# Selected-block attention of a two-block transformer: another slab order, query slabs between the groups, four compressed heads per transpose and value matmul

**Profile.** The page is one execution under the profiler, slowest core; times in us unless marked ns, Lnnn a source line. Parts: engine busy times, 40 slices in busy tenths (PEclk is TensorE's granted clock), DMA queues, the critical chain, the costliest instruction groups (busy, mean ns, idle before and its releaser), DMA issues.

```text
span 2383.3 us, 42250 instructions
## 1 busy us (share of the span) xinstructions
PE 2248.0 (94%) x17761; PEld 2183.6 (92%) x17775; DVE 1543.7 (65%) x2069; ACT 954.3 (40%) x1208; POOL 103.0 (4%) x54
## 2 busy tenths in 40 slices
PE   7999869999999999999999998889999999979998
PEld 6999768999999998899999997779999998969998
DVE  6777764777777545665456558967557556576555
ACT  3334333433533444443344343134435334434433
POOL 0000000000000000000000003700000000000000
PEclk9999888999999987999999999999999999999999
DMA  7776431777576341045535542214454443322552
GB/s 317 300 282 262 173 118 66 297 298 285 229 283 265 142 176 54 1 171 216 178 141 188 182 161 104 89 71 162 177 191 154 182 178 122 142 89 102 193 181 88
DMA packets 52942, 417.61 MB, mean 175 GB/s; under 512 B 5872, under 2 KB 6000, under 8 KB 6768
## 3 DMA queue, kind: packets, MB, share of 16 engines
q1 hardware_dynamic: 52848, 416.27, 46.9%
HBM read 415.20 MB, written 1.05 MB: 175 GB/s over the span
## 4 chain that ended last, share of the span: by engine, by line
PE 79%; DVE 13%; ACT 3%; issue 2%; DMA 2%; POOL 1%; SPq 0%; DVEq 0%; ACTq 0%
PE AB L261 15%; PE AB L263 15%; PE AB L262 15%; PE Y L261 8%; PE Y L262 8%; PE Y L263 8%; DVE lo L1474 4%; DVE qT L2074 2%; ACT hi L1071 2%; PE Y L786 2%; PE M L576 2%; DMA raw<-slabs 1%; PE M L529 1%; PE N L819 1%; PE Y L801 1%
## 5 line engine op out<-in xcount | busy, mean ns | idle before, releaser
L1474 DVE TENSOR_TENSOR lo<-raw,hi 128x2048 fp32r<-128x2048 f32 x322 | 748.4, 2327 | 519.6 <-ACT hi L1071 519.3
L261 PE MATMUL AB<-h_hi,hi 128*128 128x256 f32 x3072 | 876.9, 285 | 11.9 <-DVE ada_raw L2084 5.8
L262 PE MATMUL AB<-h_lo,hi 128*128 128x256 f32 x3072 | 871.1, 284 | 0.0
L263 PE MATMUL AB<-h_hi,lo 128*128 128x256 f32 x3072 | 871.0, 284 | 0.0
L1071 ACT ACTIVATE hi<-raw 128x2048 fp32r<-128x2048 f32 x322 | 613.6, 1908 | 531.1 <-PE Y L263 285.5
L261 PEld LDWEIGHTS AB<-h_hi,hi 128*128 128x128 f32 x3072 | 591.6, 193 | 16.1 <-DVE ada_raw L2084 6.8
L262 PEld LDWEIGHTS AB<-h_lo,hi 128*128 128x128 f32 x3072 | 591.6, 193 | 0.1
L263 PEld LDWEIGHTS AB<-h_hi,lo 128*128 128x128 f32 x3072 | 591.4, 192 | 0.0
L261 PE MATMUL Y<-g_hi,hi 128*128 128x256 f32 x1280 | 362.2, 283 | 0.0
L262 PE MATMUL Y<-g_lo,hi 128*128 128x256 f32 x1280 | 362.2, 283 | 0.0
L263 PE MATMUL Y<-g_hi,lo 128*128 128x256 f32 x1280 | 362.2, 283 | 0.0
(11 more groups left out here) (309 smaller groups left out, 2348.5 us busy)
## 6 DMA issues: line engine op xcount, KB each, us to landing
raw<-slabs SPq DMA_DIRECT2D x322, 1024.0 KB, 4.8
ada_raw<-ada SPq DMA_DIRECT2D x35, 2048.0 KB, 7.8
kT<-ada SPq DMA_DIRECT2D x1, 1024.0 KB, 10.2
vt<-ada SPq DMA_DIRECT2D x1, 1024.0 KB, 12.2
x<-x_t SPq DMA_DIRECT2D x1, 1024.0 KB, 14.2
out_t<-x SPq DMA_DIRECT2D x4, 256.0 KB, 2.3
vec<-vectors SPq DMA_DIRECT2D x1, 462.0 KB, 3.7
hf<-constants SPq DMA_DIRECT2D x1, 401.0 KB, 14.4
```

Of the source, the lines that this page charges most:

```text
L261: nc.tensor.matmul(out_, w_hi, r_hi, start=start, stop=False, **kw)
L262: nc.tensor.matmul(out_, w_hi, r_lo, start=False, stop=False, **kw)
L263: return nc.tensor.matmul(out_, w_lo, r_hi, start=False, stop=stop, **kw)
L1474: nc.vector.tensor_tensor(lo[slot][:, :], raw[slot][:, :], hi[slot][:, :].bitcast(F32), ALU.subtract).then_inc(lo_done[slot], 1)
```

**Old kernel.**

| quantity | value |
|---|---|
| time, median of 3 | 2388.68 us (2374.8, 2389.15, 2388.68) |
| profiled execution: its own time | 2385.95 us |
| profiled execution: span | 2383.3 us |
| mean granted clock | 0.965 |
| TensorE busy | 2248.0 us (94%) |
| VectorE busy | 1543.7 us (65%) |
| ScalarE busy | 954.3 us (40%) |
| chain that ended last, by engine | PE 79%, DVE 13%, ACT 3%, issue 2%, DMA 2% |

**Task.**

```python
def nsa_attention(h, w_in, cmp_pe, cmp_w1, cmp_w2, gate_b, w_out):
    z = h @ w_in
    q, kv_c, kv_s, kv_w, g = jnp.split(z, [...], axis=-1)       # 1024, 256, 256, 256, 48
    gates = jax.nn.sigmoid(g + gate_b).reshape(B, S, G, R, 3)
    def compress(t, pe, w1, w2):                                 # blocks of 32, stride 16: 15 of them
        blk = t[:, cidx] + pe[:, None, :]
        ...
        return jax.nn.silu(blk @ w1) @ w2
    k_cmp, v_cmp = compress(kv_c[:, :, 0], ...), compress(kv_c[:, :, 1], ...)
    ...
        p_c = masked_softmax(q k_cmp * scale, cmp_end <= t);  o_c = p_c v_cmp
        p_s = masked_softmax(q k_selected * scale, kpos <= t); o_s = p_s v_selected
        p_w = masked_softmax(q k_window * scale, kpos <= t);   o_w = p_w v_window
        return gb[..., 0:1] * o_c + gb[..., 1:2] * o_s + gb[..., 2:3] * o_w
    ...
    return from_blocks(o) @ w_out
```

**Modification.** The weight slabs are loaded in another order: keys, values, gates and compression first, then the first query slab. The other three query slabs are computed inside the attention, each in quarters between groups. The attention goes by four heads at a time (`j`), for both query tiles, in 32 groups instead of 40; scores run one group ahead instead of two. The mask of a group is one matmul with a broadcast operand. Two compressed heads share a score matmul, and four share one transpose and one value matmul against a block-diagonal value matrix. The batches become two for each `j` and tile, with gates of all three branches taken at once. The result is turned in pairs of chunks inside the attention, the last pair after it.

```diff
-        LEAD = {"mla": 1, "nsa": 2, "diff": 1}
+        LEAD = {"mla": 1, "nsa": 1, "diff": 1}
+        NSA_SLABS = [4, 5, 6, 7, 8, 9, 10, 11, 0, 1, 2, 3, 12, 13, 14, 15]
...
         def nsa_groups():
+            def keyed(j, t, branch, tiles):
+                g, nk = j // 2, (t + 1) * P
+                return dict(
+                    units=[(qT[:, tile, t * P:(t + 1) * P], kT[:, 4 * (branch - 1) + 2 * g + m, 0:nk])
+                           for tile in tiles for m in range(2)],
+                    mask=(t * P, ident_b[:, :], causal_b[:, :]), nk=nk, room=nk, tiles=t + 1, keys=("q", j),
+                    batch=4 * j + 2 * t + branch - 1, sums=4 * branch + 2 * (tiles[0] % 2), new=branch == 1,
+                    pv=[((256 if branch == 1 else 0) + (2 * (tile % 2) + m) * 64,
+                         [vt[:, i, (branch - 1) * P + g * 64:(branch - 1) * P + (g + 1) * 64] for i in range(t + 1)])
+                        for tile in tiles for m in range(2)])
+            for j in range(4):
+                g = j // 2
+                for t in range(TT):
+                    pair = (2 * j, 2 * j + 1)
+                    split_ = [pair] if t == 0 else [pair[0:1], pair[1:2]]
+                    gs += [keyed(j, t, 1, tiles) for tiles in split_]
+                    gs.append(dict(
+                        units=[(qT[:, tile, t * P:(t + 1) * P],
+                                kcz[:, :, g:g + 2 * (NCMP - 1) + 1:2]) for tile in pair],
+                        mask=(0, ident_b[:, :], cmp_b[:, t, :]), nk=NCMP, room=NCMP, heads=4, keys=("cmp", 0),
+                        batch=4 * j + 2 * t, sums=0, new=False, flat=True, values=("cmp", 0),
+                        pv=[(0, [vblk[g]])]))
+                    gs += [keyed(j, t, 2, tiles) for tiles in split_]
...
+                    if "mask" in gr:
...
+                        for u, (q_ap, k_ap) in enumerate(gr["units"]):
+                            nc.tensor.matmul(bank[:, u * w:(u + 1) * w], q_ap, k_ap, start=(u == 0), stop=False,
+                                             skip_group_check=True)
...
+                        nc.tensor.matmul(out_, l_ap, r_ap.unsqueeze(1).to_broadcast([P, n, r]), start=False, stop=True,
+                                         skip_group_check=True).then_inc(s_ready, 1)
+                        return
...
+                    if gr.get("flat"):
+                        w = gr["heads"] * gr["room"]
+                        nc.tensor.transpose(turn_bank(G)[0:w, 0:P], pr[:, G % 3, 0:w], ident[:, :]).then_inc(t_ready, 1)
+                        return
...
+                def query_part(j, part):
+                    def run():
+                        if part == 0:
+                            held["slab"], held["outs"] = slab(), halves(result("a"))
...
+                        cc, k0 = part // 2, KD // 2 * (part % 2)
+                        for k in range(k0, k0 + KD // 2):
+                            at = k * 2 * P + cc * P
+                            mm = mm3(held["outs"][cc], w_hi[:, at:at + P], w_lo[:, at:at + P], h_hi[:, k, :],
+                                     h_lo[:, k, :], k == 0, k == KD - 1)
...
+                beside = {8 * (j - 1) + s_: query_part(j, part) for j in range(1, 4)
+                          for part, s_ in enumerate((1, 2, 4, 5))}
+                beside.update({25: lambda: turn_pair(0), 27: lambda: turn_pair(1), 30: lambda: turn_pair(2)})
+                attention(nsa_groups(), LEAD["nsa"], beside)
+                turn_pair(3)
                 out_product()
...
+                # ScalarE
+                beside = {8 * (j - 1) + 6: (lambda j=j: queries(j)) for j in range(1, 4)}
+                beside.update({8 * (j - 1) + 7: next_slab for j in range(1, 4)})
...
+                # VectorE
+                def compressed_values():
...
+                    for g in range(2):
+                        ins = nc.vector.tensor_tensor(
+                            vblk[g].rearrange("p (u d) -> p u d", u=4),
+                            bk[0:4 * NCMP, g * 64:(g + 1) * 64].unsqueeze(1).to_broadcast([4 * NCMP, 4, 64]),
+                            head_of.unsqueeze(2).to_broadcast([4 * NCMP, 4, 64]), ALU.mult)
...
+                beside = {8 * (j - 1) + 7: next_slab for j in range(1, 4)}
+                beside.update({0: compressed_values, 25: lambda: turn_pair(0), 27: lambda: turn_pair(1),
+                               30: lambda: turn_pair(2)})
```

More of the change, by code:

```diff
@@ L231, in program @@
         ot_ready = sem("ot_ready")
+        nsa_ot = sem("nsa_ot")
         turned = sem("turned")
@@ L331, in program @@
         kcz = small[:, 8:8 + 4 * NCMP].rearrange("p (m n) -> p m n", m=2)
-        vcz = small[:, 72:72 + 2 * 64]
+        vblk = [hf[0:4 * NCMP, 6 + g, :] for g in range(2)]
+        head_of = small[0:4 * NCMP, 72:76]
         TAPS = 31
@@ L352, in nsa_groups @@
         def nsa_groups():
[L353 to L381, removed]
@@ L783, in scores @@
                         pe.wait_ge(p_ready, G - lead)
+                    if "mask" in gr:
+                        bank = score_bank(g, lead)
+                        w = gr["room"] if not gr.get("flat") else 2 * gr["room"]
+                        for u, (q_ap, k_ap) in enumerate(gr["units"]):
+                            nc.tensor.matmul(bank[:, u * w:(u + 1) * w], q_ap, k_ap, start=(u == 0), stop=False,
+                                             skip_group_check=True)
+                        m_at, l_ap, r_ap = gr["mask"]
+                        n, r = gr.get("heads", len(gr["units"])), r_ap.shape[-1]
+                        out_ = bank[:, 0:n * gr["room"]].rearrange("p (u r) -> p u r", u=n)[:, :, m_at:m_at + r]
+                        nc.tensor.matmul(out_, l_ap, r_ap.unsqueeze(1).to_broadcast([P, n, r]), start=False, stop=True,
+                                         skip_group_check=True).then_inc(s_ready, 1)
+                        return
                     for u, (q_ap, k_ap, bias) in enumerate(gr["units"]):
@@ L809, in values @@
                     if "values" in gr:
-                        pe.wait_ge(read_act, values_read[gr["values"]])
+                        done, count = values_read[gr["values"]]
+                        pe.wait_ge(done, count)
                     bt = b0 + gr["batch"]
@@ L880, in nsa @@
             def nsa():
-                by_chunk([result("a"), result("a")])
+                by_chunk([result("m"), result("m")])
                 for j in (2, 3):
[L883 to L886, removed]
                     features(halves(result("a")))
@@ L907, in nsa @@
+                bank = result("d")
                 for g in range(2):
[L908 to L910 removed]
+                    mm = nc.tensor.matmul(bank[0:4 * NCMP, g * 64:(g + 1) * 64], hid4[:, g, :], v("cmp_w2v", 0, 64),
+                                          start=True, stop=True)
@@ L911, in nsa @@
                 mm.then_inc(res_ready, 1)
[L912 to L915, removed]
+                values_read["cmp", 0] = (read_dve, c["read_d"])
+                held = {}
+                def query_part(j, part):
+                    def run():
+                        if part == 0:
+                            held["slab"], held["outs"] = slab(), halves(result("a"))
+                            keys_read["q", j] = c["read_a"]
+                        w_hi, w_lo, done = held["slab"]
+                        cc, k0 = part // 2, KD // 2 * (part % 2)
[3 more added lines that the diff above has]
+                                     h_lo[:, k, :], k == 0, k == KD - 1)
+                        if part == 3:
+                            mm.then_inc(done, 1)
+                    return run
@@ new lines, in turn_pair @@
+                def turn_pair(pair):
+                    pe.wait_ge(nsa_ot, 2 * pair + 2)
+                    bank = result((h_ready, c["h"] + 2 * pair + 2))
+                    for cc in range(2):
+                        for t in range(TT):
+                            at = (2 * pair + cc) * P
+                            mm = nc.tensor.transpose(bank[:, cc * T + t * P:cc * T + (t + 1) * P],
+                                                     ot[:, t, at:at + P], ident[:, :])
+                    mm.then_inc(turned, 1)
@@ L1241, in attention @@
                         act.wait_ge(t_ready, G - 2)
-                    if gr["sums"] == 0 and bt >= 3:
-                        act.wait_ge(o_read, bt - 2)
-                    for u in range(len(gr["units"])):
+                    if "new" in gr:
+                        if gr["new"] and gr["sums"] == 4 and gr["batch"] >= 4:
+                            act.wait_ge(o_read, bt - 3)
+                        to_sums = nsums[:, gr["batch"] // 2 % 2, :]
+                    else:
+                        if gr["sums"] == 0 and bt >= 3:
+                            act.wait_ge(o_read, bt - 2)
+                        to_sums = sums[:, bt % 3, :]
+                    for u in range(gr.get("heads", len(gr["units"]))):
```

(73 more changed lines are left out.)

89 lines of the change are left out of this document (55 added, 34 removed).

**Predicted.** The prediction took TensorE to bound the kernel from 930 us on, idle time at both ends counting too. It summed 10 + 4 + 6 + 6 - 5 = 21 us, so 2389 becomes about 2367 us, range 2350 to 2386.

**Outcome.** The edit hardly moved the run time (-0.27%).

The changed kernel took 2375.93 us (median of 20 runs, 2370.79 to 2378.99) against 2380.38 us for the kernel before on the same chips: a ratio of 0.9973, 95% interval 0.9962 to 0.9983. That is 6.4 us less by the ratio, where 21 us were forecast. The time lies inside the forecast range; the gain is less than a third of what was forecast. The three runs of the kernel before that the forecast started from lay high (2388.68 us, against 2380.38 us over twenty), so the time says less than the gain.

What follows compares the result with a forecast made beforehand.

Steps and rivals of the forecast that it cites:

- The removed matmuls: In the attention: fewer transposes, score and value instructions and single masks take 10 us of TensorE work off.
- The start: After the compression: a full query slab and quarters remove about 4 us idle; full clock returning sooner gives an estimated 6 us.
- The end: In 1000 to 1010 us: three of four turns made earlier and smaller last batches take 6 us off.
- What is given back: Scores one group ahead, not two; the last eight groups lack query matmuls to fill with: 5 us charged.
- The short lead, the rival: In most of 32 groups TensorE waits about 1 us, pulling the clock down: near 2400 us; no separate chance given.

**Why the prediction was wrong.**

The sum was 10 us of removed matmuls, 4 us of idle time and 6 us of clock at the start of the attention, 6 us at its end, less 5 us given back: 21 us. Measured were 6.4 us by the ratio of the two kernels. In the traces the stage of this attention, from the small ScalarE instruction that opens the layer to the last turned chunk of the result, fell from 204.6 to 195.9 us, by 8.7 us. Below, "clock loss" is TensorE's busy time times what the granted clock lacks to full speed, and ratios are to the kernel before. There is one trace for each kernel, and differences of a few us between two stages can be chance.

**The removed matmuls: right.** They were costed from instruction slots of 0.11 us (narrow) and 0.245 us (256 columns). TensorE's work at full clock in the stage fell from 162.9 to 152.5 us, 10.4 us. A value product of four compressed heads took 0.63 us for two instructions, not 0.49.

**The start: right where it was forecast, and lost again later.** The 4 us of idle time around the beginning of the attention went (4.1 us less idle in the stage with the new slab order alone). The long stretch at half clock shrank from 50 to 26 us, and its clock loss from 21.4 to 12.0 us; with the new slab order alone it was 13.8 us. So the forecast 6 us of clock were there, with some more. But that kernel, with only the slab order new, took 2376.1 us, 5 us less than before, and its clock loss over the whole stage was just 1.9 us smaller: its old groups fell back to half clock further on. The changed kernel lost part of the clock again behind the gaps told below.

**The end: right in size, mostly not from the turns.** Turning three of four pairs of chunks inside the attention, with smaller last batches, was put at 6 us. From the last group's maximum to the last turned chunk the time fell from 13.2 to 7.6 us. With the conversion moved as told below it was 7.4 us with three pairs turned inside, and 8.3 us with all turns after the attention, so the turns give about 1 us of it. They took it back in the groups: those two kernels took 2361.57 us (turns inside, ratio 0.9909) and 2355.17 us (turns after, 0.9898), with overlapping intervals, and the last eight groups took 26.2 us with the turns inside against 18.5 us. There ScalarE's and VectorE's halves of a turn stand between maximum, exponential and copy, the chain that TensorE waits for, and a weight conversion stands right ahead of the first of them. With the turns inside and hardly any conversion the eight groups took 20.4 us, so most of the loss is these two meeting.

**What is given back: the step that failed.** The prediction charged 5 us for scores that run one group ahead instead of two, and thought of the last eight groups, which have no query matmuls to fill with. It did not look at what else the change puts between the groups. The main cause of the small gain is the place of the three weight slab conversions inside the attention, a cost that the sum did not have. VectorE's half of a conversion stood ahead of the copy of the transposed weights and had to wait for ScalarE's half, itself behind the exponentials of the same group: VectorE idle 2.89 us, then 2.29 us of conversion, TensorE idle 3.61 us, for a slab that is needed only in the output product, 90 us later. TensorE waited 11.6 us for the copy in all. Its idle time in the stage rose from 14.3 to 19.9 us, where the sum had it fall, and behind each of the three gaps the clock went to half speed for some us (0.57 over 936 to 944 us). With VectorE's half a group later, and nothing else changed, the kernel took 2361.57 us, a ratio of 0.9909 against 0.9973: about 15 us (8 to 22 by the intervals), as much as the 14.6 us that were missing; the stage fell by 10.9 us. With the conversions left in place but cut to 128 of 2048 columns it took 2359.73 us, no measurable difference from that. So the three conversions cost about 15 us at this place, and a group later nearly nothing but for the third, which met the first turn.

**The short lead, the rival: real, but not what decided.** With the new groups and the new slab order, and all query products, conversions and turns outside the attention, one group ahead took 2366.86 us and two ahead 2355.28 us. So a bare short lead costs about 10 us, twice the charge. In the changed kernel the query quarters cover most of it: with the later conversion and the turns outside, one group ahead had a stage of 178.1 us, against 179.2 us for two ahead with nothing inside (these two differ in the place of the query products as well). The prediction's outcome on the other side, about 1 us of waiting in most of the 32 groups, did not come; TensorE's waits for the copy were few and long, 11.6 us in four.

**A term that was not seen.** The new groups are worth more than their instructions. By the ratios of 0.9979 for the new order alone and 0.9878 for the new order with the new groups and smaller batches, two ahead in both, they take off some 24 us; the stage says 19.2 us, of which 11.5 us are work and 7.6 us clock. Part of it is the end (13.2 us with the old batches, 8.4 us with the new). The rest of the clock part lies in the groups: in the same slab order, the stage with the 40 old groups had three more stretches at half clock than the one with the new groups. Two of its falls, and one of the kernel before, came with no gap just before them, close behind matmuls of single compressed heads (scores of 15 columns, or values of 15 rows by 64 columns), which the new groups merge. No run changed these alone, so that they are the reason is not shown. The Trainium skill ("TensorE: Matmul & The Clock Gate", Part 1, section "What's actually happening") describes the slow clock as the resting state, which activity releases. The traces agree for the gaps (TensorE busy 2.39 us of 6, then 0.57 of the clock) and for the full clock behind full-width products. In the narrow products the records show TensorE busy all the time at half clock, so busy time in the records doesn't tell the two cases apart.

**Luck.** That the time came to lie inside the forecast range is in part luck: the forecast started from 2389 us, 8 us above the median of twenty, and an unseen gain of the new groups stood against the unseen cost of the conversions.

**What to carry to other kernels.**

Before work is put into the gaps of a pipeline, write down for each engine what stands behind it in program order: an instruction that waits for another engine holds everything after it, even when the engine, like VectorE here, has 35% of its time free. Of a conversion made by two engines in turn, put the second half a step after the first: here one group later was worth about 15 us. And keep two such fillers apart, as the moved conversion and the first turn met and cost some 6 us. And price each part of a bundle separately: here the merged groups with the new slab order and smaller batches took the kernel to 0.9878 of its time, and the overlap and short lead put around them gave most of it back (0.9973).

**What the hardware showed that was not expected.**

- A gap of about 3.6 us on TensorE cost more than itself: moving VectorE's half of three conversions one group later took 6.4 us of idle time and 5.5 us of clock loss out of the stage.
- The clock does not fall at every wait. With the conversion later, TensorE was busy 5.62 to 5.63 of 6 us at the first two places and the clock stayed at 1.00; at the third it was busy 4.54 of 6 us at a clock of 0.72.
- Busy all the time in the records does not mean full speed: over the compression of the changed kernel (850 to 876 us) TensorE is shown busy 26.00 of 26.00 us, at 0.54 of the clock. Of its 132 matmul instructions there, 109 have 30 or 48 columns.
- The clock can fall with no gap before it: in the kernel with only the slab order changed, TensorE had no idle time from 929 to 936 us, and the same two score instructions went from 0.44 to 0.79 us at 932 us.
